# Merge made with channels on partitions and handed straight to the output projection

**Trace summary.** One profiled execution on the slowest core, in us unless ns is written; L12 is line 12 of the kernel. 1 busy time (PEld: TensorE's weight loads), 2 busy tenths in 40 slices (PEclk: granted clock), 3 DMA queues, 4 the chain that ended last, 5 costly groups with the idle time before them and its releaser, 6 DMA issues. The chain is left out here.

```text
span 3533.0 us, 54424 instructions
## 1 busy us (share of the span) xinstructions
PE 3070.6 (87%) x23420; PEld 1647.0 (47%) x23420; DVE 1409.4 (40%) x2936; ACT 999.0 (28%) x1928; POOL 219.5 (6%) x169
## 2 busy tenths in 40 slices
PE   7789998886799999699995877887989899985996
PEld 3455665555655555444442322334455555542432
DVE  3566676676447657600023110103332424333122
ACT  2344444453125565500021000002324242410001
POOL 0222221221000000000000000000000000000001
PEclk9899999998799999799997999998999999996998
DMA  4122222222122221243057999974211121027997
GB/s 178 53 71 79 73 85 69 84 83 66 68 73 68 85 90 42 102 151 119 0 215 321 421 421 421 421 281 161 75 48 51 48 75 48 0 94 290 427 427 309
DMA packets 118063, 546.90 MB, mean 155 GB/s; under 512 B 32209, under 2 KB 35009, under 8 KB 82497
## 3 DMA queue, kind: packets, MB, share of 16 engines
q1 hardware_dynamic: 111776, 524.69, 38.4%
q0 software_dynamic: 3456, 12.58, 1.0%
q10 hardware_dynamic: 2592, 6.16, 0.4%
HBM read 511.74 MB, written 31.65 MB: 154 GB/s over the span
## 5 line engine op out<-in xcount | busy, mean ns | idle before, releaser
L2364 PE MATMUL mh_ps<-mh_w_ahead,xmT 128*128 128x512 f32 x768 | 336.5, 593 | 0.0
L2099 PE MATMUL ex_ps<-ex_ring,ex_xs 128*64 128x512 f32 x896 | 242.8, 630 | 54.5 <-DMA ex_ring<-expert_slabs_in 44.8
L536 PE MATMUL rw_ps<-hT,rw_w 128*128 128x512 f32 (+1 forms) x640 | 264.7, 540 | 9.9 <-PEq L63 5.8
L2364 PEld LDWEIGHTS mh_ps<-mh_w_ahead,xmT 128*128 128x128 f32 x768 | 144.7, 190 | 167.2 <-issue 165.2
L2099 PEld LDWEIGHTS ex_ps<-ex_ring,ex_xs 128*64 128x64 f32 x896 | 81.5, 145 | 205.8 <-issue 203.4
L1315 PE MATMUL sg_ps<-hTp,sg_w 128*128 128x512 f32 x384 | 171.6, 600 | 0.0
L536 PEld LDWEIGHTS rw_ps<-hT,rw_w 128*128 128x128 f32 x640 | 112.4, 194 | 88.7 <-issue 78.2
L2348 PE MATMUL mh_ps<-xmT,mh_w_ahead 128*128 128x512 f32 x256 | 125.1, 623 | 14.8 <-PEq L63 8.6
L2183 DVE TENSOR_TENSOR ex_hid<-ex_hid,ex_ps 128x512 f32<-128x512 f32 x16 | 11.0, 688 | 287.5 <-PE ex_ps L2099 287.5
L3007 PE MATMUL ge_ps<-ge_ring,ge_xs 128*64 128x512 f32 x512 | 116.0, 606 | 2.8 <-DVE ge_xs L3111 2.8
L1841 PE MATMUL se_ps<-se_w,se_mT 128*128 128x512 f32 x256 | 113.6, 601 | 5.1 <-DMA se_w<-w_out_in 5.1
(11 more groups left out here) (619 smaller groups left out, 5288.3 us busy)
## 6 DMA issues: line engine op xcount, KB each, us to landing
ex_ring<-expert_slabs_in SPq DMA_DIRECT2D x148, 1024.0 KB, 27.0
ge_ring<-expert_slabs_in SPq DMA_DIRECT2D x50, 2048.0 KB, 15.6
mh_w_ahead<-head_slabs_in SPq DMA_DIRECT2D x16, 2048.0 KB, 7.8
rw_mod_w<-mod_w_in SPq DMA_DIRECT2D x64, 384.0 KB, 4.1
ex_first<-expert_slabs_in SPq DMA_DIRECT2D x22, 1024.0 KB, 26.2
rw_mod_w<-ada_in SPq DMA_DIRECT2D x64, 256.0 KB, 3.1
sg_kern<-cum_dram SPq DMA_DIRECT2D x64, 256.0 KB, 3.3
ex_ring<-expert_slabs_in SPq DMA_DIRECT2D x7, 2048.0 KB, 14.0
```

The lines of the kernel that those rows point to most:

```text
L536: mm = pe.matmul(where[j, part], w[:, k, P * j:P * j + P], tokens, start=k == 0, stop=k == KC - 1)
L2099: mm = pe.matmul(ps[halves[j], bank, :], src[:, k, halves[j]], home(g + j)[0][:, k, :], start=k == 0, stop=k == KC - 1)
L2364: mm = pe.matmul(ps[:, 4 + t, :], xmT[:, k, P * t:P * t + P], w[:, slot, k, :], start=k == 0, stop=k == KC - 1)
```

**Timings so far.**

- time, median of 3 runs (lowest, highest): 3537.15 us (3528.91, 3541.47)
- span of the profiled execution: 3533.0 us
- PE busy: 3070.6 us (87%)
- DVE busy: 1409.4 us (40%)
- ACT busy: 999.0 us (28%)
- PE in the merge, 1550 to 1782 us of the span: busy all of the time, granted clock 1.00
- queue of SyncE, mean over the span: 154 GB/s read and written

**Computes.**

```python
def merge(ya, yb, gates, p):
    ga, gb = jnp.split(jax.nn.sigmoid(gates.astype(F32)), 2, axis=-1)
    ya = jnp.einsum('blc,cd->bld', ya, p['proj_a'])      # 1024 -> 1024
    yb = jnp.einsum('blc,cd->bld', yb, p['proj_b'])      # 2048 -> 1024, yb is RMS-normed per token
    return jnp.einsum('bld,de->ble', ga * ya + gb * yb, p['w_out']).astype(gates.dtype)
...
        x = x + g1 * rms_norm(ml, norm1_post[l])
        h2 = rms_norm(x, norm2_pre[l]) * (1 + sc2) + sh2
        x = x + g2 * rms_norm(ec_moe(h2, router[l], ...), norm2_post[l])
```

**Patch.** The merge now puts channels on partitions: an item is one block of 128 channels for all 512 tokens, the weights are the stationary operand and the activations the moving one. So `rstd` has to lie along the free axis: VectorE builds `diag`, the identity scaled by `rstd`, TensorE multiplies it by a matrix of ones, and ScalarE keeps the row. TensorE makes those four small matmuls between the products `j` 1 and `j` 2 of the first two items. The result `mT` goes to `settle` as it is, without transposes, and the first half of `w_out` is loaded during the merge. (In `settle`, `m` is now None for this call.)

```diff
--- before.py
+++ after.py
@@ -1684,15 +1684,19 @@
                     link(dve.tensor_tensor(ssq[:, :], ssq[:, :], ssg[:, g, :], ALU.add))
 
 
-def merge(nc, hT, ya_dram, yb_dram, ssq, ssq_dram, gates, proj_a, proj_b, m, ga, gb):
-
-    NTT = SEQ // P
+def merge(nc, cst, hT, ya_dram, yb_dram, ssq, ssq_dram, gates, proj_a, proj_b, mT, w, gb, ahead):
+
+    NTT, PER, NB = SEQ // P, 512 // P, D // P
+    ga = w[:, 0:4, :, :].rearrange("p j k n -> p (j k n)").rearrange("p (k n) -> p k n", n=512)
+    gate = w[:, 4:6, :, :].rearrange("p j k n -> p (j k n)").rearrange("p (a j n) -> p a j n", a=2, j=2)
     with ExitStack() as keep:
         sb = lambda name, shape: keep.enter_context(nc.sbuf_tensor(name, shape, F32))
         yaT, ybT, rstd = sb("yaT", [P, KC, SEQ]), sb("ybT", [P, 2 * KC, SEQ]), sb("yb_rstd", [P, NTT])
         pa, pb = sb("mg_pa", [P, KC, 512]), sb("mg_pb", [P, 2 * KC, 512])
-        gate = sb("mg_gate", [P, 2, 2, 512])
-        ps = keep.enter_context(nc.psum_tensor("mg_ps", [P, 8, 512], F32))
+        diag, row = sb("mg_diag", [P, SEQ]), sb("mg_row", [P, SEQ])
+        ps = keep.enter_context(nc.psum_tensor("mg_ps", [P, 8, 512], F32, allow_name_mangling=True))
+        tile = lambda t: slice(P * t, P * t + P)
+        ROW = 7
         with stage(nc) as (s, block, _):
             landed = [s.ga_in, s.gb_in, s.pa_in, s.pb_in]
             done = [s.ga_done, s.gb_done, s.pa_done, s.pb_done]
@@ -1708,14 +1712,17 @@
                 rows = ssq_dram.rearrange("(w t r) -> r w t", t=4, r=2)
                 for r in range(2):
                     sp.dma_start(rstd[64 * r:64 * r + 64, :], rows[r], allow_slow_non_contiguous=True).then_inc(s.ssq_in, 16)
+                dst, src = ahead
+                sp.dma_start(dst, src).then_inc(s.ahead_in, 16)
                 for j, (dst, src) in enumerate(((ga, gates[1]), (gb[:, :, :], gates[3]), (pa[:, :, :], proj_a[1]), (pb[:, :, :], proj_b[1]))):
-                    sp.wait_ge(done[j], NTT)
+                    sp.wait_ge(done[j], PER)
                     sp.dma_start(dst, src).then_inc(landed[j], 16)
+                sp.wait_ge(s.ahead_in, 16)
 
             @block.tensor
             def _(pe):
                 def product(n, j):
-                    half, t = n // NTT, n % NTT
+                    half, b = n // PER, n % PER
                     w, src, nk, off = ((ga, hT, KC, CTX), (gb, hT, KC, CTX), (pa, yaT, KC, 0), (pb, ybT, 2 * KC, 0))[j]
                     if j == 0 and n >= 2:
                         pe.wait_ge(s.merged, n - 1)
@@ -1726,14 +1733,21 @@
                         pe.wait_ge(s.ya_in, 16)
                     if j == 3:
                         pe.wait_ge(s.yb_in, 16)
+                        if n == 1:
+                            pe.wait_ge(s.row_kept, 1)
                     for k in range(nk):
-                        mm = pe.matmul(ps[:, 4 * (n % 2) + j, :], src[:, k, off + P * t:off + P * t + P], w[:, k, :], start=k == 0, stop=k == nk - 1)
+                        mm = pe.matmul(ps[:, 4 * (n % 2) + j, :], w[:, k, tile(b)], src[:, k, off:off + SEQ], start=k == 0, stop=k == nk - 1)
                     mm.then_inc(done[j], 1)
 
                 for j in range(4):
                     for n in range(2):
                         product(n, j)
-                for n in range(2, 2 * NTT):
+                    if j == 1:
+                        pe.wait_ge(s.diagonal, 1)
+                        for t in range(NTT):
+                            mm = pe.matmul(ps[:, ROW, tile(t)], cst("ones"), diag[:, tile(t)], start=True, stop=True)
+                        mm.then_inc(s.row_spread, 1)
+                for n in range(2, NB):
                     for j in range(4):
                         product(n, j)
 
@@ -1741,7 +1755,9 @@
             def _(act):
                 act.wait_ge(s.mean, 1)
                 act.activation(rstd[:, :], rstd[:, :], ACT.Sqrt).then_inc(s.root, 1)
-                for n in range(2 * NTT):
+                act.wait_ge(s.row_spread, 1)
+                act.copy(row[:, :], ps[:, ROW, :]).then_inc(s.row_kept, 1)
+                for n in range(NB):
                     if n >= 2:
                         act.wait_ge(s.merged, n - 1)
                     for j in range(2):
@@ -1755,19 +1771,23 @@
                 dve.tensor_scalar(rstd[:, :], rstd[:, :], 1.0 / 2048, EPS, ALU.mult, ALU.add).then_inc(s.mean, 1)
                 dve.wait_ge(s.root, 1)
                 link(dve.reciprocal(rstd[:, :], rstd[:, :]))
-                for n in range(2 * NTT):
-                    t, b = n % NTT, 4 * (n % 2)
-                    cols = slice(512 * (n // NTT), 512 * (n // NTT) + 512)
+                for t in range(NTT):
+                    ins = dve.tensor_scalar(diag[:, tile(t)], cst("ident"), rstd[:, t:t + 1], None, ALU.mult)
+                ins.then_inc(s.diagonal, 1)
+                dve.wait_ge(s.row_kept, 1)
+                for n in range(NB):
+                    b = 4 * (n % 2)
                     ga_n, gb_n = gate[:, n % 2, 0, :], gate[:, n % 2, 1, :]
                     dve.wait_ge(s.gates, 2 * n + 2)
+                    link(dve.tensor_tensor(gb_n, gb_n, row[:, :], ALU.mult))
                     dve.wait_ge(done[2], n + 1)
                     link(dve.tensor_tensor(ga_n, ps[:, b + 2, :], ga_n, ALU.mult))
                     dve.wait_ge(done[3], n + 1)
-                    link(dve.scalar_tensor_tensor(gb_n, ps[:, b + 3, :], rstd[:, t:t + 1], gb_n, ALU.mult, ALU.mult))
-                    dve.tensor_tensor(m[:, t, cols], ga_n, gb_n, ALU.add).then_inc(s.merged, 1)
-
-
-def settle(nc, cst, source, rows, norm, x_in, x_out, cols, head, lg, xT=None, xn_dram=None, xn_keep=None, x_keep=None, ahead=()):
+                    link(dve.tensor_tensor(gb_n, ps[:, b + 3, :], gb_n, ALU.mult))
+                    dve.tensor_tensor(mT[:, n, :], ga_n, gb_n, ALU.add).then_inc(s.merged, 1)
+
+
+def settle(nc, cst, source, rows, norm, x_in, x_out, cols, head, lg, xT=None, xn_dram=None, xn_keep=None, x_keep=None, ahead=(), turned=None):
 
     NTT, H, KB = SEQ // P, 2, 8
     STEPS = ((0, 0), (1, 0), (0, 1), (1, 1), (2, 0), (2, 1), (3, 0), (3, 1))
@@ -1779,6 +1799,9 @@
     head_w, NL = head
     with ExitStack() as keep:
         sb = lambda name, shape: keep.enter_context(nc.sbuf_tensor(name, shape, F32, allow_name_mangling=True))
+        if turned is not None:
+            mT, w = turned[0], (turned[1], sb("se_w", [P, KB, 512]))
+            left, right = mT, lambda k, h: w[h][:, k, :]
         if m is not None:
             mT, w = sb("se_mT", [P, KB, SEQ]), sb("se_w", [P, H, KB, 512])
             left, right = mT, lambda k, h: w[:, h, k, :]
@@ -1809,6 +1832,8 @@
                 sp.dma_start(x[:, :, :], x_in.rearrange("(t p) d -> p t d", p=P)).then_inc(s.x_in, 16)
                 if m is not None:
                     sp.dma_start(w[:, 1, :, :], slabs[1]).then_inc(w_in[1], 16)
+                if turned is not None:
+                    sp.dma_start(w[1][:, :, :], slabs[1]).then_inc(w_in[1], 16)
                 sp.dma_start(g[:, :], gain).then_inc(s.cols_in, 16)
                 sp.dma_start(sc[:, :], sc_col, allow_slow_non_contiguous=True).then_inc(s.cols_in, 16)
                 sp.dma_start(sh, sh_col, allow_slow_non_contiguous=True).then_inc(s.cols_in, 16)
@@ -1835,6 +1860,8 @@
                         pe.wait_ge(s.mT_by_dve, t + 1)
                         pe.wait_ge(s.mT_by_act, t + 1)
                         pe.wait_ge(w_in[h], 16)
+                    if turned is not None and h and ks[0] == 0:
+                        pe.wait_ge(w_in[1], 16)
                     if t >= 2 and ks[0] == 0:
                         pe.wait_ge(s.taken, H * (t - 2) + h + 1)
                     for k in ks:
@@ -3321,9 +3348,9 @@
                 cum_dram = scratch("cum_dram", (NCH - CCH, 2, SSM_H, SSM_C))
                 ssm_branch(nc, cst, hT, hTp, a["dt_slab"], a["dt_bias"], a["a_log"], tok, ssq, a["xbc_blocks"], a["z_slabs"], a["conv_pars"],
                            a["ssm_d"], a["ssm_gain"], yb_dram, cum_dram, w, wz, a["gates"])
-            m = late.enter_context(nc.sbuf_tensor("m", [P, 4, D], F32, side="right"))
-            merge(nc, hT, ya_dram, yb_dram, ssq, scratch("ssq_dram", (SEQ,)), a["gates"], a["proj_a"], a["proj_b"], m,
-                  w[:, 0:4, :, :].rearrange("p j k n -> p (j k n)").rearrange("p (k n) -> p k n", n=512), wz)
+            mT, w_out0 = (late.enter_context(nc.sbuf_tensor(name, [P, KC, 512], F32, side="right")) for name in ("mT", "w_out0"))
+            merge(nc, cst, hT, ya_dram, yb_dram, ssq, scratch("ssq_dram", (SEQ,)), a["gates"], a["proj_a"], a["proj_b"], mT, w, wz,
+                  (w_out0[:, :, :], a["w_out"][0]))
         with ExitStack() as moe:
             sb = lambda name, shape: moe.enter_context(nc.sbuf_tensor(name, shape, F32, allow_name_mangling=True))
             scat, ye = sb("scat", [P, 8, SEQ]), sb("ye", [P, 8, D])
@@ -3333,8 +3360,8 @@
```

(4 more changed lines are left out.)

**After the run.** About level: a run takes 0.32% more time than it did.

| | before | after |
|---|---|---|
| time, median of 5 runs each (lowest, highest) | 3537.15 us (3528.91, 3541.47) | 3546.63 us (3543.77, 3550.80) |
| ratio, 95% interval | | 1.0032 (1.0020 to 1.0043) |
| span of the profiled execution | 3533.0 us | 3544.6 us |
| merge, from its first DMA issue to that of settle | 279.4 us | 297.9 us |
| settle, to the first DMA issue of the next stage | 86.1 us | 79.0 us |

The median of the kernel before is now that of five runs, the three named further up among them, and has not moved by it. The change made the kernel 9.5 us slower by the medians, which is 0.27%. The ratio in the table, 1.0032, is estimated from all runs and not from the two medians alone. One trace of each kernel puts the difference in two places.

What follows compares the result with a forecast made beforehand. TensorE was taken to bound the kernel at both places where the change acts. A loss of 17.5 us in the merge and a gain of 7.2 us in settle made it 10.3 us slower, 3547.5 us, between 3539 and 3554.

Steps and rivals of the forecast that it cites:

- The wait for the factor: Start of the merge: TensorE waits for the RMS factor before the first proj_a product; with the small matmuls, 16 us lost.
- The low clock after the gap: Merge, after TensorE's wait: the first records run slowly, adding 1.5 us to the loss.
- The gain in settle: Start of settle: products start at once and the third ends at 1808.1 instead of 1815.3 us, 7.2 us won.
- The second half of the weights: Start of settle: with 2 MB less ahead of it, it lands 5 us sooner, at 1801.2 instead of 1806.2 us.
- the first two products: Start of settle: they end at 1798.6 us, before the second half of the weights, so a short wait remains.
- both parts together, transposes and load: Start of settle: transposes, copies and the wait for the first weights, 1784.8 to 1793.0 us, no longer precede the products.
- The sum: Whole kernel: 17.5 us lost in the merge, 7.2 us won in settle, 10.3 us slower, 3547.5 us.
- slower by over 0.3%: Whole kernel: outcome given chance 0.50, against 0.43 for within 0.3% and 0.07 for faster by over 0.3%.
- The strongest way to the other side: Merge: factor lands near 1535 us, before the gate products end; only 2 us lost, settle gain stays, 3532 us; no chance stated.

**Why the prediction was right.**

**The main cause.** The kernel is slower because TensorE now stands still for the RMS factor: 14.7 us of wait, and with the low clock behind it and the small matmuls the merge grew from 279.4 to 297.9 us. With the small matmuls alone moved behind the first product with proj_b, the merge took 281.5 us and the kernel 3532.39 us, 0.9988 of the time before (0.9979 to 0.9997). With the factor's two reads alone moved ahead of 8 MB of loads in SyncE's queue, the merge took 280.3 us and the kernel 3529.91 us. So the changed form of the merge itself, with other operands, four small matmuls and more work on VectorE, costs less than 1 us. The factor is late because its reads stand behind 12 MB of loads in one queue: these take about 31 of its 43 us. In the 12 us before, the queue moves little (51 GB/s against 401 after), and why was not tried.

**The wait for the factor, forecast at 16 us with the small matmuls.** Right. The step was to look at when the factor landed (1547.65 us in the profile before), although nothing on the critical path used it then, and to ask what the new dependence would do with it. In the trace after, the first record of proj_a comes 46.8 us after TensorE's first record of the stage instead of 29.6: 17.2 us.

**The low clock after the gap, forecast at 1.5 us.** Right. The two proj_a products took 15.25 us instead of 13.90, 1.35 us. The small matmuls took 2.07 us after the wait and 1.05 us without one; that 1.0 us is the clock's too, and it was already inside the 16 us. Together the loss was 18.5 us where I had summed 17.5. Half a microsecond of the difference was at the very start of the stage, where the first gate products took 16.4 us instead of 15.9. That is not the change's doing: they took 16.4 us also in the kernel before with only the early load, and 15.9 us in the changed kernel with the factor read earlier.

**The gain in settle, forecast at 7.2 us.** Right in size: 86.1 us became 79.0 us. The second half of the weights was forecast 16.4 us after the stage's start, and the third product started after 16.5. One detail was wrong: I let the first two products run at full clock and end 2.6 us ahead of those weights. They ran partly at low clock (15.67 us instead of 13.9), which filled most of that wait and cost nothing.

**What makes the gain.** I had put it on both parts together, transposes and load. The runs split it. With the early load alone in the kernel before, settle took 79.7 us, 6.4 of the 7.1 us; with the transposes taken away and the load put back into settle it took 87.0 us, no gain at all. Either way the weights of the output projection set the pace. Without the early load TensorE waits 10.3 us for their first half. With it, TensorE would wait for the second half, and the transposes fill that time: the product that needs it started 17.3 us after the stage with transposes and 16.5 us without. This split rests on one trace of each kernel. In the one with the transposes and the early load the clock stayed up during the transposes (3.69 us instead of 5.35); with a low clock they would have cost at least 1.7 us more (an estimate from these two times). The new merge brings 0.7 us beyond the load, and the kernel before with the early load alone is the fastest that was run by the medians, 3526.66 us, 0.9977 of before (0.9968 to 0.9986).

**The sum.** 10.3 us slower was forecast, 3547.5 us; the medians say 9.5 us, 3546.63 us, and the two traces 11.6 us. An agreement to 0.8 us is finer than the runs can tell (7 to 15 us by the interval of the ratio), so that much of it is luck; the two terms, 18.5 and 7.1 us in the traces, are what bears the forecast out. The chance given to slower by over 0.3% was 0.50, and the ratio of 1.0032 stands right at that border, its interval on both sides of it; the medians alone, 0.27% apart, lie just below. The strongest way to the other side, that the factor lands in time and the kernel takes about 3532 us, didn't happen, but the two kernels that removed the wait landed there (3532.39 and 3529.91 us).

**What to carry to other kernels.**

When a change moves a small value from the end of a chain of work to its middle, look up when that value lands in the profile of the kernel before: an arrival that held TensorE up nowhere can be 13 us too late for its new place. A tiny read behind megabytes in one queue lands with the megabytes; issue it ahead of them, or put its first use behind work that is ready. Before giving transposes a price, see which load ends last beside them: here they were hidden behind weights, and loading the first half of the weights early gave nearly all of the gain (6.4 of 7.1 us) without touching the layout.

**What I had not expected of the hardware.**

The clock after the short gap between the two stages differs from kernel to kernel. Each has about 2.4 us of idle TensorE there. The views by stretches (columns: stretch, length, busy time and records of PE, PEld, DVE, ACT and POOL, granted clock, DMA share, GB/s), first of the kernel before, from settle's start:

```profile
1784.80:1793.00 8.20, 5.36 (x33) 5.15 (x33) 2.77 (x4) 2.34 (x4) 0.00 (x0) 0.79 0.87 326
1793.00:1797.00 4.00, 4.00 (x6) 1.81 (x7) 1.01 (x1) 0.00 (x0) 0.00 (x0) 0.59 0.98 351
```

The kernel after, from settle's start:

```profile
1803.00:1807.00 4.00, 3.93 (x6) 1.80 (x7) 0.00 (x0) 0.00 (x0) 0.00 (x0) 0.61 0.72 204
1807.00:1811.00 4.00, 4.00 (x10) 1.70 (x10) 1.23 (x1) 0.00 (x0) 0.00 (x0) 0.97 0.99 360
```

The changed kernel with the small matmuls moved behind the first product with proj_b, through the start of settle and the wait for the second half of the weights:

```profile
1789.80:1794.00 4.20, 4.20 (x10) 1.97 (x11) 0.00 (x0) 0.00 (x0) 0.00 (x0) 1.00 0.66 213
1794.00:1803.70 9.70, 9.70 (x23) 3.99 (x21) 1.23 (x1) 0.00 (x0) 0.00 (x0) 1.00 1.02 411
1803.70:1806.20 2.50, 0.07 (x1) 0.00 (x0) 0.00 (x0) 0.00 (x0) 0.00 (x0) 0.98 0.84 149
1806.20:1810.00 3.80, 3.79 (x5) 1.70 (x6) 0.49 (x3) 1.38 (x4) 0.00 (x0) 0.56 0.84 285
```

Its timeline at that second gap:

```profile
1806.21 15.63 PE L1868 MATMUL se_ps<-se_w,mT 128*128 128x512 f32 x32 [2.44 <-DMA se_w<-w_out_in]
```

The kernel before with the early load, from settle's start:

```profile
1785.00:1788.60 3.60, 3.48 (x32) 3.51 (x33) 2.01 (x3) 1.77 (x3) 0.00 (x0) 1.00 0.59 188
1788.60:1792.00 3.40, 3.40 (x10) 1.57 (x9) 1.28 (x3) 0.58 (x1) 0.00 (x0) 1.00 0.88 311
```

After equal gaps the clock fell in the kernel before (0.79 over the transposes) and in the kernel after (0.61), and stayed at 1.00 in the kernel before with the early load and at the first gap of the one with the small matmuls later. In the changed kernel with the factor read earlier the first two products took 15.67 us, as in the kernel after. In the kernel with the small matmuls later it fell after the next gap, which was as short (2.44 us, then 0.56), and there nothing hid it: the third and fourth products took 15.63 us instead of 14.00, and settle 80.6 us instead of 79.0. What decides which short gap is punished was not tried.
